# Spreading modulation tiles between projection blocks, and sharing a recurrence's work among engines

**Trace summary.** The page is one execution under the profiler, slowest core; times in us unless marked ns, Lnnn a source line. Parts: engine busy times, 40 slices in busy tenths (PEclk is TensorE's granted clock), DMA queues, the critical chain, the costliest instruction groups (busy, mean ns, idle before and its releaser), DMA issues. The chain is left out here.

```text
span 2584.9 us, 35181 instructions
## 1 busy us (share of the span) xinstructions
PE 2078.8 (80%) x15470; PEld 1218.3 (47%) x15470; DVE 713.7 (28%) x1197; ACT 343.0 (13%) x692; POOL 102.2 (4%) x116
## 2 busy tenths in 40 slices
PE   7889988655556666667888885479899999999999
PEld 2334655222223222323544442146696884767873
DVE  3445744001001110112312220047543320561000
ACT  3001411000010000001101100022442000131000
POOL 0001100000000000000111100000020000100000
PEclk9899998999999999998999999999999999999999
DMA  9575307999999999999999999983403893314550
GB/s 386 212 273 213 148 1 328 421 424 424 423 424 420 420 424 418 420 405 425 423 423 424 424 423 425 423 305 118 152 3 98 279 324 130 114 66 131 163 203 25
DMA packets 159050, 755.19 MB, mean 292 GB/s; under 512 B 12265, under 2 KB 75881, under 8 KB 102194
## 3 DMA queue, kind: packets, MB, share of 16 engines
q1 hardware_dynamic: 158898, 752.94, 72.9%
HBM read 751.85 MB, written 1.05 MB: 291 GB/s over the span
## 5 line engine op out<-in xcount | busy, mean ns | idle before, releaser
L1260 PE MATMUL psum<-ring,arena 128*32 128x320 f32 x4064 | 361.9, 473 | 268.5 <-DMA ring<-w_gate_dram 137.9
L1260 PEld LDWEIGHTS psum<-ring,arena 128*32 128x32 f32 x4064 | 113.4, 112 | 427.4 <-DMA ring<-w_up_dram 161.1
L710 PE MATMUL psum<-arena,ring 128*128 128x256 f32 x1408 | 305.1, 379 | 0.7 <-DMA ring<-w_ffn_in_dram 0.7
L1326 PE MATMUL psum<-ring,arena 128*32 128x512 f32 x1344 | 208.3, 604 | 104.9 <-DMA ring<-w_down_dram 104.9
L710 PEld LDWEIGHTS psum<-arena,ring 128*128 128x128 f32 x1408 | 267.0, 190 | 38.6 <-issue 2.5
L608 PE MATMUL psum<-ring,arena 128*128 128x512 f32 x480 | 214.7, 609 | 26.3 <-DMA ring<-w_in_dram 17.5
L2465 DVE TENSOR_TENSOR arena<-arena,psum 128x320 f32<-128x320 f32 (+1 forms) x32 | 16.7, 520 | 553.6 <-PE psum L1260 547.5
L608 PEld LDWEIGHTS psum<-ring,arena 128*128 128x128 f32 x480 | 93.3, 196 | 145.4 <-issue 142.4
L1326 PEld LDWEIGHTS psum<-ring,arena 128*32 128x32 f32 x1344 | 48.2, 109 | 240.4 <-DMA ring<-w_down_dram 165.3
L1784 DVE SCALAR_TENSOR_TENSOR ring<-ring,cols 128x2048 f32<-128x2048 f32 x42 | 106.0, 2524 | 69.5 <-DMA ring<-w_mod_dram 68.4
L741 PE MATMUL psum<-ring,arena 128*128 128x512 f32 x288 | 124.0, 592 | 0.0
(11 more groups left out here) (388 smaller groups left out, 2167.1 us busy)
## 6 DMA issues: line engine op xcount, KB each, us to landing
ring<-w_gate_dram SPq DMA_DIRECT2D x127, 1376.0 KB, 18.1
ring<-w_up_dram SPq DMA_DIRECT2D x127, 1376.0 KB, 18.1
ring<-w_down_dram SPq DMA_DIRECT2D x112, 1536.0 KB, 20.0
ring<-w_mod_dram SPq DMA_DIRECT2D x72, 1024.0 KB, 8.0
ring<-w_ffn_in_dram SPq DMA_DIRECT2D x88, 512.0 KB, 6.0
ring<-w_ffn_out_dram SPq DMA_DIRECT2D x14, 1536.0 KB, 8.4
ring<-w_in_dram SPq DMA_DIRECT2D x16, 1024.0 KB, 9.8
ring<-hyb_w_dram SPq DMA_DIRECT2D x10, 1024.0 KB, 16.7
```

Source lines behind the costliest of these rows:

```text
L710: ins = nc.tensor.matmul(b[:, i * 256:(i + 1) * 256], ws[k // 4][:, k % 4, u, i * P:(i + 1) * P], R(XT + k * 256, 256), start=(k == 0), st ...
L1260: ins = nc.tensor.matmul(banks[u][c][32 * j:32 * j + 32, 0:GMAIN], R(XST + k * HALF + e * CAP, CAP), w3[:, 64 * c:64 * c + 64, QGROUP * j: ...
L1326: ins = nc.tensor.matmul(ybanks[half][32 * c:32 * c + 32, :], stationary, w, start=((half, c) not in begun), stop=(unit >= 36), skip_group ...
```

**Old kernel.**

- median of 3 runs: 2591.98 us
- profiled execution, its own time: 2586.67 us
- span of the profile: 2584.9 us
- busy: TensorE matmul: 2078.8 us (80%)
- busy: VectorE: 713.7 us (28%)
- busy: ScalarE: 343.0 us (13%)
- busy: GpSimd: 102.2 us (4%)
- DMA: 755.19 MB, mean 292 GB/s

**Task.**

```python
mod = silu_c @ w_mod[l] + b_mod[l]            # 1024 x 6144
mod_c = silu_cc @ w_mod[l] + b_mod[l]
sh1, sc1, gt1, sh2, sc2, gt2 = jnp.split(mod[:, None, :], 6, axis=-1)
h = modulate(rms_norm(x, g_pre1[l]), sh1, sc1)
hc = modulate(rms_norm(ctx, g_pre1[l]), sh1c, sc1c)
qn, kn, vn, qh, zf, zb, ih, gh = split_cols(h @ w_in[l])     # 8 blocks of 512 columns
...
# gla_chunked: once for each direction, 4 heads, chunks of 32 tokens
q_dec = qc * jnp.exp(b)
k_dec = kc * jnp.exp(-b)
a = jnp.where(lower, jnp.einsum('bhnck,bhnsk->bhncs', q_dec, k_dec), 0.0)
o_intra = jnp.einsum('bhncs,bhnsv->bhncv', a, vc)
kv = jnp.einsum('bhnck,bhncv->bhnkv', kc * jnp.exp(b_end - b), vc)
decay = jnp.exp(b_end[:, :, :, 0, :])
def step(s, inp):
    dec, upd = inp
    return dec[..., None] * s + upd, s
```

**Patch.** The tiles beside the blocks are spread as 2, 4, 5, 5, 4, 4, 4, 4. Where a block has five, the next block's first half is listed, and loaded, ahead of the fifth. A block waits for each bank at that bank's first matmul. VectorE weighs modulation tiles ahead of a block's evictions, except for the last two of the sixth block, which go behind the gates. In the recurrence VectorE copies the transposed keys, the scores go by token tile, and GpSimd multiplies the second direction's state by its decay.

```diff
-        WEIGHED = (2, 2, 6, 6, 4, 4, 4, 4)
+        WEIGHED = (2, 4, 5, 5, 4, 4, 4, 4)
...
             def project(tag, key, tiles, n, arriving=None):
                 banks = {t: next_bank((tag, key, t)) for t in tiles}
-                for t in tiles:
-                    if nth((tag, key, t)) > 1:
-                        pe.wait_ge(bank_drained[bank_of((tag, key, t))], nth((tag, key, t)) - 1)
                 for h in range(2):
-                    enlist((tag, key, h))
+                    if (tag, key, h) not in order:
+                        enlist((tag, key, h))
...
                     for t in tiles:
+                        if h == 0 and nth((tag, key, t)) > 1:
+                            pe.wait_ge(bank_drained[bank_of((tag, key, t))], nth((tag, key, t)) - 1)
...
-                for part in weighed_beside(n):
+                for i, part in enumerate(weighed_beside(n)):
+                    if i == 4:
+                        enlist(("in1", IN1_BLOCKS[n + 1], 0))
                     weighed_part(*part)
...
-            for d in range(2):
-                for t in range(TT):
+            for t in range(TT):
+                for d in range(2):
                     for which in range(2):
                         pe.wait_ge(bank_drained[bank_of(("hgT", which, d, t))], nth(("hgT", which, d, t)))
-            for d in range(2):
-                for t in range(TT):
                     b = next_bank(("hgA", d, t))
...
             for n, c in enumerate(IN1_BLOCKS):
+                for part in weighed_beside(n)[0:2 if n in (0, 5) else None]:
+                    if part == ("mod2_0", 2, 0):
+                        v.wait_ge(bank_filled[bank_of(("mod1", 1))], nth(("mod1", 1)))
+                    weigh_modulation(*part, sum_at(*part[0:2]), "c1" if part[0] == "mod1" else "c2")
                 for t in range(0 if c in (4, 5, 7) else TT):
...
-                    if t == 0:
-                        for part in weighed_beside(n)[0:2]:
-                            weigh_modulation(*part, sum_at(*part[0:2]), "c1" if part[0] == "mod1" else "c2")
-                for part in weighed_beside(n)[0 if c in (4, 5, 7) else 2:]:
...
                     modulation_gates("mod1")
+                    for part in weighed_beside(n)[2:]:
+                        weigh_modulation(*part, sum_at(*part[0:2]), "c2")
...
+                    tag = ("hgT", 1, d, t)
+                    v.wait_ge(bank_filled[bank_of(tag)], nth(tag))
+                    ins = v.tensor_copy(R(KDT + (2 * d + t) * HALF, HALF), result(tag))
...
+                    if d == 0:
+                        if i >= 1:
+                            v.wait_ge(hgrn_state_read, 2 * i - 1)
+                        ins = v.tensor_tensor(new.rearrange("p (h e) -> p h e", h=4),
+                                              old.rearrange("p (h e) -> p h e", h=4), bc(dec, [P, 4, P]), ALU.mult)
...
+                    else:
+                        v.wait_ge(second_state_decayed, tally.due(second_state_decayed))
...
-                    for which, at in ((0, QDT), (1, KDT)):
-                        tag = ("hgT", which, d, t)
+                    tag = ("hgT", 0, d, t)
...
+            for i in range(7):
+                t, j = divmod(7 - i, 4)
+                old, new = R(SBUF_STATE(1, i % 2), HALF), R(SBUF_STATE(1, 1 - i % 2), HALF)
...
+                    g.wait_ge(hgrn_state_read, 2 * i)
+                    g.wait_ge(bank_drained[bank_of(("hgkv", i - 1, 1))], nth(("hgkv", i - 1, 1)))
+                ins = g.tensor_tensor(new.rearrange("p (h e) -> p h e", h=4), old.rearrange("p (h e) -> p h e", h=4),
+                                      dec.to_broadcast([P, 4, P]), ALU.mult)
+                ins.then_inc(second_state_decayed, 1)
...
             for n, c in enumerate(IN1_BLOCKS):
-                proj_in("in1", T["w_in"], c * 512, 512, c)
+                proj_in("in1", T["w_in"], c * 512, 512, c, 1 if n and WEIGHED[n - 1] > 4 else 0)
...
+                for i, (tag, p, k) in enumerate(weighed_beside(n)):
+                    if i == 4:
+                        proj_in("in1", T["w_in"], IN1_BLOCKS[n + 1] * 512, 512, IN1_BLOCKS[n + 1], 0, 1)
```

More of the change, by code:

```diff
@@ L167, in program @@
         hgrn_state_read = semaphore("hgrn_state_read")
+        second_state_decayed = semaphore("second_state_decayed")
         affinity_ready = semaphore("affinity_ready")
@@ L2036, in _ @@
                     v.wait_ge(bank_drained[bank_of(tag)], nth(tag))
-                    if t == 0:
-                        for part in weighed_beside(n)[0:2]:
-                            weigh_modulation(*part, sum_at(*part[0:2]), "c1" if part[0] == "mod1" else "c2")
-                for part in weighed_beside(n)[0 if c in (4, 5, 7) else 2:]:
-                    if part == ("mod2_0", 2, 0):
-                        v.wait_ge(bank_filled[bank_of(("mod1", 1))], nth(("mod1", 1)))
-                    weigh_modulation(*part, sum_at(*part[0:2]), "c1" if part[0] == "mod1" else "c2")
                 if n == 0:
@@ L2113, in _ @@
                 for t in range(TT):
-                    v.wait_ge(intra_zeroed, tally.due(intra_zeroed))
+                    tag = ("hgT", 1, d, t)
+                    v.wait_ge(bank_filled[bank_of(tag)], nth(tag))
+                    ins = v.tensor_copy(R(KDT + (2 * d + t) * HALF, HALF), result(tag))
+                    ins.then_inc(bank_drained[bank_of(tag)], 1)
+                    v.wait_ge(bank_drained[bank_of(tag)], nth(tag))
+            v.wait_ge(intra_zeroed, tally.due(intra_zeroed, 4))
+            for t in range(TT):
+                for d in range(2):
                     am = R(PC + 2 * D + (2 * d + t) * HALF, HALF).rearrange("p (h c) -> p h c", h=4)
@@ L2127, in _ @@
                     dec = sm(128 + ((d * 2 + t) * 4) * 4, 16).rearrange("p (h n) -> p h n", h=4)[:, :, j:j + 1]
[L2128 to L2133, removed]
+                    if d == 0:
[3 more added lines that the diff above has]
+                                              old.rearrange("p (h e) -> p h e", h=4), bc(dec, [P, 4, P]), ALU.mult)
+                        ins.then_inc(vector_done, 1)
+                        v.wait_ge(vector_done, tally.gave(vector_done))
+                    else:
+                        v.wait_ge(second_state_decayed, tally.due(second_state_decayed))
                     v.wait_ge(bank_filled[bank_of(("hgkv", i, d))], nth(("hgkv", i, d)))
@@ L3025, in _ @@
                 for t in range(TT):
-                    for which, at in ((0, QDT), (1, KDT)):
-                        tag = ("hgT", which, d, t)
[L3028 to L3031, removed]
+                    tag = ("hgT", 0, d, t)
+                    a.wait_ge(bank_filled[bank_of(tag)], nth(tag))
+                    ins = a.copy(R(QDT + (2 * d + t) * HALF, HALF), result(tag))
+                    ins.then_inc(bank_drained[bank_of(tag)], 1)
+                    a.wait_ge(bank_drained[bank_of(tag)], nth(tag))
             a.wait_ge(bank_drained[bank_of(("hgA", 1, 1))], nth(("hgA", 1, 1)))
@@ L3399, in _ @@
                 g.wait_ge(intra_zeroed, tally.gave(intra_zeroed))
+            for i in range(7):
+                t, j = divmod(7 - i, 4)
+                old, new = R(SBUF_STATE(1, i % 2), HALF), R(SBUF_STATE(1, 1 - i % 2), HALF)
+                dec = sm(128 + ((2 + t) * 4) * 4, 16).rearrange("p (h n) -> p h n", h=4)[:, :, j:j + 1]
+                if i == 0:
+                    g.wait_ge(bank_drained[bank_of("decay")], nth("decay"))
+                    g.wait_ge(bank_drained[bank_of(("hgs", 1))], nth(("hgs", 1)))
+                else:
+                    g.wait_ge(hgrn_state_read, 2 * i)
[3 more added lines that the diff above has]
+                ins.then_inc(second_state_decayed, 1)
+                g.wait_ge(second_state_decayed, tally.gave(second_state_decayed))
             def h3(at):
@@ L3541, in mod_in, with proj_in @@
                     weights_in((tag, p, k), (w[k * P:(k + 1) * P, p * 2048:(p + 1) * 2048], lambda s: s[:, 0:2048]))
-            def proj_in(tag, w, at, n, key):
-                for h in range(2):
+            def proj_in(tag, w, at, n, key, h0=0, h1=2):
+                for h in range(h0, h1):
                     src = w[h * 512:(h + 1) * 512, at:at + n].rearrange("(k p) n -> p k n", p=P)
@@ L3597, in _ @@
             for n, c in enumerate(IN1_BLOCKS):
-                proj_in("in1", T["w_in"], c * 512, 512, c)
+                proj_in("in1", T["w_in"], c * 512, 512, c, 1 if n and WEIGHED[n - 1] > 4 else 0)
                 if n == 0:
                     rows_in(R(CX, 2048), T["ctx"], ctx_loaded)
-                for tag, p, k in weighed_beside(n):
+                for i, (tag, p, k) in enumerate(weighed_beside(n)):
+                    if i == 4:
+                        proj_in("in1", T["w_in"], IN1_BLOCKS[n + 1] * 512, 512, IN1_BLOCKS[n + 1], 0, 1)
                     mod_in(tag, T["w_mod"] if tag == "mod1" else T["w_mod_2"][0], p, k, k + 1)
```

**Effect.** The kernel now needs 1.6% less time.

The changed kernel takes 2549.48 us (median of 4 runs, 2546.98 to 2552.10), beside 2592.07 us for the kernel before: a ratio of 0.9839, with a 95% interval of 0.9822 to 0.9856, that is 37 to 46 us less. Between the two profiled executions the span falls from 2584.9 to 2545.2 us, by 39.7 us. The median lies 2.5 us under the lower end of the forecast range.

A forecast was written before the change was run, and what follows sets the result against it. TensorE and the idle ahead of it bound the projections, VectorE's four operations each recurrence step. Net 25 us in the projections, about 4 for the earlier update and 1 for GpSimd made 30 us: likeliest 2562 us, range 2552 to 2576.

The forecast's parts named there:

- the order of the loads made the waits: Input projections: weights queue behind the sixth modulation tile's load; listing the first half earlier removes waits of 10.8 and 6.7 us.
- The forecast cost: Input projections: four tiles instead of two beside the second block hold back the third block's weights, minus 2 us.
- about 5 us for gates: Input projections: gates come late behind two weighings on VectorE; moving those behind gains about 5 of 5.96 us waited.
- 5 of some 7 us that slow matmuls cost: Input projections: matmuls after the waits ran slow; continuous work should give back some 5 us of these 7.
- a first state update 4 us earlier: Recurrence: sharing ScalarE's copies and going on tile by tile brings the first state update forward by about 4 us.
- 2.21 us for ScalarE's copies: Recurrence: ScalarE's copies held the scores back by 2.21 us.
- the one on GpSimd: Recurrence: one of VectorE's four operations moves to GpSimd; run fully beside, 0.7 us in six steps; 1 us counted.
- GpSimd and VectorE exclude each other: Recurrence: the engines can exclude each other, as two weighings took 11.96 us beside GpSimd's bias addition; only 1 us counted.
- what follows shifted along: Behind the recurrence: what follows starts on events and shifts along with the 30 us gained.
- 25.5 us were rounded to 25: Input projections: 22.5 us of waits plus some 5 us of slow matmuls, minus 2 us, set down as net 25 us.
- The slowest case named: Whole kernel: engines serialise in each step (plus 4 us) and weight waits remain, 2597 us; slower had chance 0.02.

**Why the prediction had the right side and the wrong size.**

**The main cause.** TensorE stood idle ahead of three of the eight projection blocks, twice for weights and once for VectorE's gates, and the blocks behind those waits began at a reduced clock. The change took away 22.3 us of idle time (10.80 + 6.71 + 5.96 + 0.99 us before; 0.94 + 1.22 us after) and 6.9 us of slow matmuls (172.9 us for the second to the last block before, 166.0 us after). The whole went from 2592.07 to 2549.48 us, a ratio of 0.9839 (0.9822 to 0.9856). With the change to the projections alone, and the recurrence as it was, the kernel took 2560.33 us against 2590.49 us, a ratio of 0.9883 (0.9868 to 0.9898): that is the larger part, about 30 us.

**Where the weights came from.** The prediction said that the order of the loads made the waits: the sixth modulation tile needs the slot that the running block frees last, and the next block's weights queue behind it. That held. The sync engine's timeline shows it ahead of the fourth block. In the kernel before, six modulation tiles and then the weights (`w_in`):

```profile
56.81 34.66 SPq L3537 DMA_DIRECT2D ring<-w_mod_dram  x6
...
92.46 1.32 SPq L3537 DMA_DIRECT2D ring<-w_in_dram  x2
```

In the changed kernel the block's first half goes ahead of the tile that must wait:

```profile
79.34 0.38 SPq L3559 DMA_DIRECT2D ring<-w_in_dram  x1
93.08 0.33 SPq L3559 DMA_DIRECT2D ring<-w_mod_dram  x1
```

Before, issuing the six took 34.66 us, to the end of the block ahead (49.67 + 41.44 = 91.11 us), and the weights followed at 92.46 us; after, their first half is issued at 79.34 us, while the block ahead still runs. With the old spread of the tiles and the old order of the loads put back into the changed kernel, waits of 10.57 and 6.80 us returned and the kernel took 2574.66 us. The forecast cost, a wait ahead of the third block, came too: 0.94 us where 2 us were counted.

**Where the gates came from.** The prediction counted about 5 us for gates that stand behind two weighings on VectorE. The mechanism held and the term was too small: 6.8 us went, 5.7 of waits and 1.1 in the gates' own matmuls. VectorE's timeline in the kernel before:

```profile
187.62 4.74 DVE L1784 SCALAR_TENSOR_TENSOR ring<-ring,cols 128x2048 f32<-128x2048 f32 x2
...
193.05 2.87 DVE L1815 TENSOR_TENSOR gates<-psum,arena 128x512 f32<-128x512 f32 x4
```

And in the changed kernel, where the gates wait only for their matmuls:

```profile
166.16 2.87 DVE L1815 TENSOR_TENSOR gates<-psum,arena 128x512 f32<-128x512 f32 x4 [0.61 <-PE psum L537]
```

With VectorE's old order and the wait for all of a block's banks put back, the wait of 5.96 us returned, 0.99 us ahead of the gates' matmuls with it, and the blocks behind ran 2.9 us longer (58.14 against 55.20 us). The stretch of the projections grew by 9.4 us.

**The clock.** The prediction gave back 5 of some 7 us that slow matmuls cost; it was all 6.9 us. In the first wait of the kernel before the granted clock reads 0.59, and in the block behind it 0.92: 0.50 at the block's start (101.90 to 105.00 us), the lower of TensorE's two levels (1.2 of 2.4 GHz), and 1.00 from 107.00 us on. In the third wait it reads 0.50. After the change the blocks from the third to the fifth and the last two read 1.00. Filling the two waits of the kernel before with matmuls, with the weights no earlier behind the block ahead, brought the blocks behind them from 30.17 and 30.00 us to 27.73 us each: idleness cost that time, not the loads or VectorE beside them. The Trainium skill, "TensorE: Matmul & The Clock Gate", section "HAM oscillation — how this bites in real kernels", describes this: a wait for a DMA between groups of matmuls lets the clock fall, so that the next group starts at half rate. The trace agrees, with 0.59 in the wait, 0.50 at the start of the block and 30.17 us for the whole of it.

**The recurrence.** The forecast of a first state update 4 us earlier held: 12.2 us behind the first transpose instead of 16.15, and with the decay products back on VectorE it stayed at 12.2 us. So that part is the shared copies and the scores by tile; which of the two gave how much was not run. Two waits of TensorE are gone there, 2.21 us for ScalarE's copies and 1.12 us for VectorE's masks, of which the prediction had named only the first.

The step that failed by the most for its size is the one on GpSimd. The prediction set 0.7 us in each of six steps against the chance that GpSimd and VectorE exclude each other, and counted 1 us for it all. It was 3.6 us, measured by putting the decay products back on VectorE: the step fell from 2.89 to 2.41 us, six times, and 0.7 us more came from the first step, which the prediction left out. The exclusion is there, but it costs less than was set aside. VectorE starts its product first and keeps 0.69 us; GpSimd's takes 1.46 us, against 1.05 us beside VectorE's copies out of PSUM, and ends 0.91 us behind VectorE's (308.76 to 309.67 us). Meanwhile VectorE does the first direction's addition, so that only 0.28 us of waiting is left in a step.

The Trainium skill, "SBUF — State Buffer", section "Who interferes with whom", says that a VectorE instruction with two SBUF inputs contends with a GpSimd instruction that reads SBUF, and that whoever issues first holds the port. Both orders are in these traces. In the recurrence VectorE is first, and GpSimd is the one that takes longer. In the kernel before GpSimd was first with the bias addition, and the weighing of VectorE that began at 248.07 us took 8.69 us instead of 2.35 us; it ended 2.15 us behind the addition (256.76 against 254.61 us). The addition, and the four weighings about it with their shortest, median and longest time in ns:

```profile
245.11 9.50 POOL L3383 TENSOR_TENSOR arena<-arena,consts 128x4096 f32<-128x4096 f32 x1 [244.67 <-DMA arena<-bias_dram]
...
L1784 DVE SCALAR_TENSOR_TENSOR ring<-ring,cols x4: 2352/2796/8686, 242.6 to 256.8; 128x2048 f32<-128x2048 f32 x4
```

VectorE's additions in the recurrence, with one input in PSUM, keep 0.69 us beside GpSimd.

**The sum.** From the traces: 16.6 us for the weights' waits (17.5 less 0.9), 6.8 us for the gates (5.7 of waits, 1.1 in the gates' matmuls), 6.9 us for the clock, 4.0 us for the earlier first update and 3.6 us for GpSimd make 37.9 us, where the forecast's terms made 30. At the output projection, behind the recurrence, the kernel is 38.0 us ahead (361.63 to 323.64 us), at the first expert's matmuls 39.1 us, at the end 39.7 us: what follows shifted along, as forecast, and gave nothing back. That 37.9 and 38.0 us meet so closely is in part luck: the second block began 0.8 us later, and a last read of the state that ran 0.85 us shorter, which is no term of the sum, makes up for it. The medians differ by 42.6 us, with 37 to 46 us as the interval; the 2.9 us beyond the traces are scatter between runs, as the profiled executions took 2586.67 and 2546.98 us, 5.4 and 2.5 us under the medians. Four terms erred in the same direction: the gates (5 for 6.8 us), the clock (5 for 6.9), the new wait (2 for 0.9) and GpSimd (1 for 3.6), and 25.5 us were rounded to 25. The range left 10 us below the likeliest time of 2562 us; the terms alone took 8 of them, the 1.7 us gained behind the recurrence and the 2.9 us of scatter the rest. The slowest case named, 4 us above the time before, is 2596 us and not 2597.

**What to carry to other kernels.**

In a ring of weight slots the place in the list decides when a load can start: put what the next block needs first ahead of the load that must wait for the running block's last slot. Price a wait of TensorE with the matmuls behind it as well: here 24.5 us of idle time cost 7 us more in slow blocks, and both came back together. When work goes to GpSimd beside VectorE, look at which of them starts first and which operations have two SBUF inputs; here the second engine still saved 0.48 us a step with its operation stretched from 1.05 to 1.46 us.

**What the runs showed of the hardware that was not expected.**

The last read of the state, 16 matmuls, took 1.92 us in the kernel before and with the change to the projections alone, and 1.07 us in the changed kernel, in the one with the decay products back on VectorE, and in the kernel before with its waits filled with matmuls, whose recurrence is unchanged. The wait ahead of it was 1.83 us before and in the last two of these, and the granted clock behind it read 0.50 before. So 0.85 us of the recurrence's gain in the traces is no merit of the change: after the same short wait the clock was sometimes low and sometimes not.

The kernel whose waits were filled with matmuls gained 2.4 and 2.3 us in the two blocks behind them, yet its ten runs spread over 10.7 us, and their median is not clearly under that of the kernel before. A gain of 5 us in a stage of this kernel can be read from a trace, but hardly from its total time.
